# Down products of a gated MLP that wait for the gated rows chunk by chunk

**Profile.** How to read it: one execution, slowest core, us unless ns; L and a number is a source line. 1 busy time by engine, 2 the same in 40 slices (tenths; PEclk the granted TensorE clock), 3 DMA queues, 4 the chain that set the end, 5 groups by cost and what they waited for, 6 DMA issues and landing times.

```text
span 1617.2 us, 33077 instructions; the slowest of 8 cores (1609.9 to 1617.2 us)
## 1 busy us (share of the span) xinstructions
PE 1505.8 (93%) x11136; PEld 993.0 (61%) x11136; DVE 906.1 (56%) x1745; ACT 716.4 (44%) x1308; POOL 421.3 (26%) x800
## 2 busy tenths in 40 slices
PE   4589999999989999999999999999999999999996
PEld 2246556566557758576675857667585766758573
DVE  1467766676656547365463736546373654637364
ACT  2356675666654325243352524334252443425242
POOL 3146776776531101111010111101011110100001
PEclk9799999999999999999999999999999999999998
DMA  9746576653399212223032122403222130312122
GB/s 178 136 92 137 138 170 138 145 138 86 103 199 173 74 45 64 64 52 102 14 95 59 51 64 52 101 15 95 59 51 65 50 102 15 95 33 50 25 52 66
DMA packets 94806, 139.30 MB, mean 86 GB/s; under 512 B 66448, under 2 KB 68656, under 8 KB 92592
## 3 DMA queue, kind: packets, MB, share of 16 engines
q1 hardware_dynamic: 86400, 100.69, 21.2%
q0 software_dynamic: 8240, 36.49, 14.9%
HBM read 124.62 MB, written 33.55 MB: 98 GB/s over the span
## 4 chain that ended last, share of the span: by engine, by line
PE 79%; DVE 7%; issue 5%; DMA 4%; ACT 3%; POOL 1%; DVEq 0%; ACTq 0%; POOLq 0%; SPq 0%
PE ps L621 20%; PE ps L608 15%; PE ps L612 15%; PE ps L583 7%; PE ps L630 6%; PE ps L550 6%; PE ps L510 3%; DMA winb<-w_in_b 3%; DVE t L903 2%; PE ps L525 1%; DMA bs2x<-mT 1%; DVE hR L932 1%; DVE sg L929 1%; PE ps L539 1%; DVE uT L917 1%
## 5 line engine op out<-in xcount | busy, mean ns | idle before, releaser
L608 PE MATMUL ps<-cT,upg 128*128 128x258 bf16 x2816 | 373.3, 273 | 0.0
L612 PE MATMUL ps<-cT,upv 128*128 128x256 bf16 x2816 | 364.0, 272 | 3.6 <-DVE uT L917 3.6
L621 PE MATMUL ps<-dn,uT 128*128 128x512 bf16 x1408 | 325.9, 393 | 37.2 <-DVE uT L917 37.2
L608 PEld LDWEIGHTS ps<-cT,upg 128*128 128x128 bf16 x2816 | 274.3, 97 | 43.2
L612 PEld LDWEIGHTS ps<-cT,upv 128*128 128x128 bf16 x2816 | 272.6, 97 | 42.3 <-issue 7.1
L728 ACT ACTIVATE t<-ps,convp 128x256 f32<-128x256 f32 x352 | 196.1, 561 | 196.1 <-PE ps L608 188.0
L951 POOL TENSOR_SCALAR ss<-ss 128x1 f32<-128x1 f32 (+1 forms) x112 | 21.5, 192 | 993.6 <-ACT sg L754 448.3
L621 PEld LDWEIGHTS ps<-dn,uT 128*128 128x128 bf16 x1408 | 140.8, 101 | 216.0 <-issue 63.6
L903 DVE SCALAR_TENSOR_TENSOR t<-ps,convp,t 128x256 f32<-128x256 f32 x352 | 169.6, 482 | 101.1 <-ACT t L728 100.6
L905 DVE SCALAR_TENSOR_TENSOR t<-ps,convp,t 128x256 f32<-128x256 f32 x352 | 170.3, 484 | 38.0 <-DVE t L903 1.4
L750 ACT ACTIVATE sg<-ps 128x1024 f32<-128x1024 f32 x32 | 32.8, 1024 | 333.1 <-PE ps L630 332.9
(11 more groups left out here) (112 smaller groups left out, 1521.9 us busy)
## 6 DMA issues: line engine op xcount, KB each, us to landing
x<-x SPq DMA_DIRECT2D x32, 512.0 KB, 4.7
hmid<-x SPq DMA_DIRECT2D x32, 512.0 KB, 8.6
hA<-hmid SPq DMA_DIRECT2D x32, 512.0 KB, 4.5
hR<-hmid SPq DMA_DIRECT2D x32, 512.0 KB, 4.7
out<-hR SPq DMA_DIRECT2D x32, 512.0 KB, 3.0
xT<-xT POOLq DMA_DIRECT2D x16, 512.0 KB, 8.6
upg<-w_up POOLq DMA_DIRECT2D x4, 1024.0 KB, 15.3
upv<-w_up POOLq DMA_DIRECT2D x4, 1024.0 KB, 15.7
```

Source lines behind the costliest of these rows:

```text
L608: mm = pe.matmul(ps(b)[:, 0:PW + 2], up[gi, 0][:, k, o:o + 128], cT[:, k, LH - 1:LH + PW + 1], start=k == 0, stop=k == 7)
L612: mm = pe.matmul(ps(b + 1)[:, 0:PW], up[gi, 1][:, k, o:o + 128], cT[:, k, LH:LH + PW], start=k == 0, stop=k == 7)
L621: mm = pe.matmul(ps(b), uT[:, ci, ts], dn[:, ci, half * 512:half * 512 + 512], start=ci == 0, stop=ci == NFC - 1)
```

**Old kernel.**

- time, median of 3 runs: 1618.42 us (1618.37 to 1620.94)
- profiled execution: 1618.72 us, span of its slowest core 1617.2 us
- spans of the 8 cores: 1609.9 to 1617.2 us
- TensorE (PE) busy: 1505.8 us, 93%
- TensorE's weight loads (PEld): 993.0 us, 61%
- VectorE (DVE) busy: 906.1 us, 56%
- ScalarE (ACT) busy: 716.4 us, 44%
- GpSimd (POOL) busy: 421.3 us, 26%
- mean granted TensorE clock, by core: 0.974 to 0.977
- chain of waits that ended last: PE 79%, DVE 7%, issue 5%, DMA 4%, ACT 3%, POOL 1%

**Task.**

```python
c = rmsnorm(h, g_ffn)
gate, val = jnp.split(c @ w_up, 2, axis=-1)            # (B, S, 2816) each
gate = dwconv3_centred(gate, conv_w, conv_b)
h = h + (jax.nn.gelu(gate, approximate=True) * val) @ w_down
pg = jax.nn.sigmoid(rmsnorm(h, g_ple) @ w_ple_gate)
h = h + (p @ w_ple_proj) * pg
return rmsnorm(h, g_final)
```

**Change tried.** Ahead of a down product, TensorE waited until all 22 chunks of the window's `uT` were counted. Now it waits, ahead of the matmul of chunk ci, until ci + 1 of them are.

```diff
                     w, ts = n // 2, slice((n % 2) * 128, (n % 2) * 128 + 128)
                     take(b, (r_added, n + 1))
-                    q.wait_ge(u_done, NFC * (w + 1))
                     for ci in range(NFC):
+                        q.wait_ge(u_done, NFC * w + ci + 1)
                         q.wait_ge(dn_in[0 if ci < 6 else 1 if ci < 14 else 2], 16)
                         mm = pe.matmul(ps(b), uT[:, ci, ts], dn[:, ci, half * 512:half * 512 + 512], start=ci == 0, stop=ci == NFC - 1)
                     mm.then_inc(dn_made)
```

**After the run.** The kernel now needs 3.5% less time.

The changed kernel takes 1563.3 us, against 1619.7 us for the kernel before in the same comparison: a ratio of 0.9651, 95% interval 0.9629 to 0.9673. The prediction was 1566 us. (Each of the two sets of four holds one execution over 1800 us in which the clock of a whole die was low; such executions are left out of every ratio here but not of the medians, and without it the median of the kernel before is 1618.4 us.)

The account below looks back on a forecast made before the run. TensorE, 93% busy, was taken to bound the kernel. The terms summed as 1618.4 - 37.2 (waits) - 16.8 (half clock) + 2 (added waits) = 1566 us, range 1560 to 1582 us.

Parts of the forecast that it names:

- The wait goes in full: At the up-to-down seam of each of 16 windows, TensorE's 2.3 us wait vanishes without new waits for late chunks: 37.2 us saved.
- The half clock comes from the idling: In down matmuls right behind the idle stretch, the clock drop is caused by it and goes too: 16.8 us saved.
- a rival at 1583 us: Half-clock stretches of the down matmuls come from load, so they stay or move; time near 1583 us, no separate chance given.
- More waits on TensorE cost 2 us: About four more semaphore waits per window on TensorE, estimated at 0.03 us each, add 2 us in all.
- Nothing behind the seam takes it back: VectorE's and ScalarE's down-stage work is released by TensorE's products and moves with them, so none of the gain is lost.
- the slower end: Waits inside an accumulation delay weight loads and the clock falls more often: over 54 us lost, about 1625 us; slower 0.01.

**Why the prediction was right, and which terms of it were mis-sized.**

The main cause of the gain is that TensorE, the engine that bounds this kernel, no longer idles for 2.3 us between the up and the down stage of each of the 16 windows. That gives back about 56 us in two parts, read on the slowest core: 39.8 us for the waits, which the profile shows as 37.2 us of idle time, and 16.8 us lost because the down matmuls behind them ran at half clock for a while. From the first to the last down matmul, with 15 of the 16 waits in between, the kernel went from 1073.5 to 1019.4 us, 54.1 us less.

**The wait goes in full: right, but 37.2 us is its idle time and not its price.** The prediction read the wait from the row of TensorE waiting for VectorE's last product (16 times, 37.2 us), and compared when chunk 21 is ready with when its matmul comes up. The changed kernel has 0.0 us of idle time ahead of the down matmuls, and chunk 21 is ready about 2.2 us before it is wanted. What the wait cost is a little more than its idle time, 2.49 us a window and not 2.32, since idle time is counted from the end of a matmul's record and the next matmul could have started about 0.16 us before that; so the term is 39.8 us, mis-sized by 2.6 us. With part of the wait put back, 24.0 us of idle time in all and no half clock, the kernel took 1589.2 us, 25.9 us over the changed kernel, and each wait of 1.49 us cost 1.66 us.

**The half clock comes from the idling, another 16.8 us: right.** The prediction took it from a surplus: 32 blocks of 44 down matmuls at 9.66 us each are 309.1 us, the line had 325.9 us. After the change it has 309.1 us. This step was an inference, with a rival at 1583 us, in which the load makes the clock fall and it would fall all the same. The run that decides it kept the wait and filled it with ten matmuls whose result is thrown away: the down products started no sooner, TensorE had 160 matmuls more to do, and the kernel was 16.2 us faster (1602.8 against 1619.0 us), with 309.1 us on the line of the down products and 16.8 us less from the first of them to the last. With the wait made 1.6 us longer in each window instead, the line had 341.9 us and the kernel took 1661.0 us. The Trainium skill, in "TensorE: Matmul & The Clock Gate", section "What's actually happening", says that the throttled clock is the default and that activity releases it; the filled run agrees, since it adds activity, removes nothing, and gets the full clock.

**More waits on TensorE cost 2 us: wrong, it is nothing.** The prediction put 0.03 us on each wait, from 0.04 us between the length of a group of gate matmuls and the start of the next group. What that gap is made of was not tried, but a wait inside an accumulation does not bring it: in the changed kernel all four waits for late chunks, three more than before, stand inside the first block, and 44 matmuls take 9.66 us with them, as in an undisturbed block of before. A kernel with one wait for the last four chunks in place of four waits had the same 1019.4 us from the first to the last down matmul. A wait whose value has been reached when the instruction comes up was free here.

**Nothing behind the seam takes it back: right.** VectorE's part of the down stage is released by TensorE's own products and came earlier with them. TensorE's waits for VectorE at the value matmuls, 3.6 us before, were 3.6 us on core 7 and 6.6 us on core 1 after. The 3 us on core 1 lie ahead of its first down product, as its stretch from the first to the last of them is 1019.4 us like core 7's. (For the slower end the prediction named a loss of over 54 us and a time of about 1625 us; from its 1566 us the latter needs 59 us. Nothing of the kind came.)

**1566 us against 1563.3 us.** With the two terms as measured, 39.8 us for the waits on VectorE and nothing for the added ones, the sum gives 1618.4 - 39.8 - 16.8 = 1561.8 us. The 1.5 us that are left are within what the runs of one kernel differ by (1618.4 to 1620.9 us before, 1561.8 to 1563.3 us after).

**What to carry to other kernels.**

Where an accumulation follows the stage that makes its operands, let each matmul wait for its own operand and not for the last one: the early matmuls cover the tail of the producer (here 2.3 us of tail under 4.5 us of matmuls), and the added waits, whose values had been reached, cost nothing that could be seen. When pricing an idle gap of TensorE, look at the matmuls behind it too: compare the busy time of the line with its count times the undisturbed time of one, and if there is a surplus, the gap costs more than its length, here 56.6 us for 37.2 us of idle time, 1.5 times. Whether the surplus belongs to the gap can be asked directly, by filling the gap with matmuls whose result nobody reads.

**What the runs showed of the hardware that was not expected.**

The half clock behind a gap does not come in proportion to the gap. At 1.5 us a window (the changed kernel with the first down product held until 21 of the 22 chunks are written) there was none in 16 windows. At 2.3 us, the kernel before had it in some windows and not in others: the surplus of 16.8 us on core 7 is ten of 16 at 1.68 us, the line of core 1 with 329.1 us comes to twelve, 20.0 us, and that of core 2 with 324.2 us to nine. At 3.9 us (62.8 us over 16 windows, with VectorE writing the last chunk four times over) all 16 had it, and the loss in one reached 2.9 us. In that window the clock had already fallen in the last microsecond of the wait, with a mean of 0.55, as the rows below show (length, busy us of PE, PEld, DVE, ACT and POOL, then the clock, DMA share and GB/s). In a window with a 2.3 us wait it stayed at 1.00 through the wait and had a mean of 0.85 over the first 1.44 us of down matmuls.

```profile
874.56:875.52 0.96, 0.00 (x0) 0.03 (x1) 0.86 (x4) 0.00 (x0) 0.64 (x3) 0.55 0.00 0
875.52:881.00 5.48, 5.48 (x13) 1.87 (x14) 0.03 (x1) 0.00 (x0) 1.06 (x1) 0.50 0.00 0
```

So cutting a gap from 2.3 to 1.5 us gave back 37.2 - 24.0 = 13.2 us of waiting and all of the clock with it, 1619.0 to 1589.2 us, 29.8 us in all. What decides in which windows a gap of 2.3 us brings the clock down was not tried and stays open.
